# RWKV-7 scan: preparation products between state and update products, outputs behind the update, in thirds

### Which function is being tuned?

```python
def _wkv7_scan(r, decay, k, v, kk, a, s0, reverse):
    def step(state, inp):
        r_t, w_t, k_t, v_t, kk_t, a_t = inp
        sa = jnp.einsum('bhvk,bhk->bhv', state, -kk_t)
        state = (state * w_t[:, :, None, :]
                 + sa[..., None] * (kk_t * a_t)[:, :, None, :]
                 + v_t[..., None] * k_t[:, :, None, :])
        return state, jnp.einsum('bhvk,bhk->bhv', state, r_t)
...
    kk = heads(k * k_k.astype(f32))
    kk = kk / jnp.maximum(jnp.linalg.norm(kk, axis=-1, keepdims=True), 1e-12)
...
    for d, s0 in enumerate((s0_f, s0_b)):
        w_raw = w0[d] + jnp.tanh(wd[:, :, d]) @ w2[d]
        decay = jnp.exp(-jnp.exp(-jax.nn.softplus(-w_raw) - 0.5))
        a = jax.nn.sigmoid(a0[d] + ad[:, :, d] @ a2[d])
        k_d = heads(k * (1 + (a - 1) * k_a))
        y_d, s_d = _wkv7_scan(r_h, heads(decay), k_d, v_h, kk, heads(a),
                              s0.astype(f32), reverse=(d == 1))
        ys.append(y_d)
        bonuses.append(jnp.sum(r_h * k_d * r_k_h, axis=-1, keepdims=True) * v_h)
        finals.append(s_d)
```

### What does the change do?

- In a scan step the preparation products stand between the state and the update products, in place of the filler product; only step 0 and steps without a preparation product keep one (before: two in steps 0 to 3 and one in the others).
- The output products of both directions go to one PSUM bank of their own, state part first, behind the updates; the state products no longer wait for the output copies. A copy covers both heads (128 partitions), two per step instead of four.
- The update products of both directions share a bank and one signal.
- VectorE's and ScalarE's preparation over 1152 columns is cut into thirds of 384, in two slots per step, one between the addition and the new state; the `lora` products come in another order. The prefix scan works in place.
- The bonus sum leaves the preparation: two operations over 1152 columns (`kds`, `rkk`) go from it, and two come into `rw_pair` (`both`), whose results are summed by the product, six wide products instead of three.
- The final context states are copied out in steps 1 to 3 of the scan instead of at its end.
- In the front, the masks and both directions' first products come ahead of the first inversion, with four masked products between its parts instead of eight.

```diff
-PREP_PE = {1: ("ss_0", "a0_0"), 2: ("ss_1", "a0_1"), 3: ("ss_2", "a0_2"), 4: ("a1_0", ), 5: ("a1_1", ), 6: ("a1_2", ),
-           7: ("kk_0", ), 8: ("kk_1", ), 9: ("kk_2", ), 10: ("w0_0", ), 11: ("w0_1", ), 12: ("w0_2", ),
-           13: ("w1_0", ), 14: ("w1_1", ), 15: ("w1_2", )}
-PREP_ACT = {4: ("sqrt", ), 5: ("kda0", ), 7: ("kda1", )}
-PREP_DVE = {1: ("ss_0", ), 2: ("ss_1", ), 3: ("ss_2", ), 5: ("inv", "wide"), 6: ("kd0", ), 8: ("kk_0", "kd1"), 9: ("kk_1", ),
-            10: ("kk_2", ), 11: ("ak0", ), 12: ("ak1", ), 13: ("kds", ), 14: ("rkk", ), 15: ("scan0", ), 16: ("scan1", )}
+PREP_PE = {0: ("a0_0", ), 1: ("a0_1", ), 2: ("ss_0", "ss_1"), 3: ("ss_2", ), 4: ("a0_2", ), 5: ("w0_0", ), 6: ("w0_1", ),
+           7: ("kk_0", ), 8: ("kk_1", ), 9: ("kk_2", ), 10: ("w0_2", ), 11: ("a1_0", ), 12: ("a1_1", ), 13: ("a1_2", ),
+           14: ("w1_0", ), 15: ("w1_1", ), 16: ("w1_2", )}
+PREP_ACT = {2: ("kda0_0", ), 3: ("kda0_1", ), 4: ("sqrt", ), 6: ("kda0_2", ), 13: ("kda1_0", ), 14: ("kda1_1", ), 15: ("kda1_2", )}
+PREP_DVE = {3: (("ss_0", "ss_1"), ("kd0_0", )), 4: (("ss_2", ), ("kd0_1", )), 5: ((), ("inv", )), 6: (("wide", ), ()),
+            7: (("kd0_2", ), ("scan0_0", )), 8: (("kk_0", ), ("scan0_1", )), 9: (("kk_1", ), ()), 10: (("kk_2", ), ("ak0_0", )),
+            11: (("ak0_1", ), ("scan0_2", )), 12: (("ak0_2", ), ()), 13: (("ak1_0", ), ()), 14: (("kd1_0", ), ("ak1_1", )),
+            15: (("kd1_1", ), ("ak1_2", )), 16: (("kd1_2", ), ("scan1_0", )), 17: (("scan1_1", ), ("scan1_2", ))}
...
             elif name.startswith("kda"):
-                d = int(name[-1])
-                t.wait(act, f"a{d}_{NC - 1}")
-                t.did(name, act.activation(rw.bk[:, d, :, 1, :], by_chunk(rw.ai[d]), ACT.Identity, bias=self.par("one_ka"),
-                                           scale=self.par("k_a")))
+                d, c = int(name[3]), int(name[-1])
+                cs = slice(c * NCH // NC, (c + 1) * NCH // NC)
+                t.wait(act, f"a{d}_{c}")
+                t.did(name, act.activation(rw.bk[:, d, cs, 1, :], by_chunk(rw.ai[d])[:, cs], ACT.Identity,
+                                           bias=self.par("one_ka"), scale=self.par("k_a")))
...
+        for name in self.dve_names(i, slot):
+            kind, c = name.split("_") if "_" in name else (name, "0")
+            c, d = int(c), int(kind[-1]) if kind[-1].isdigit() else None
+            cols, cs = slice(c * CW, (c + 1) * CW), slice(c * NCH // NC, (c + 1) * NCH // NC)
...
-            elif name == "kds":
-                t.wait(dve, "kd1")
-                dve.wait_ge(self.z_in[0], 16)
-                self.pe_t.wait(dve, f"kk_{NC - 1}")
-                ins = dve.tensor_tensor(by_chunk(rw.sq[:, :]), rw.bk[:, 0, :, 1, :], rw.bk[:, 1, :, 1, :], ALU.add)
+            elif kind[:2] == "kd":
+                self.act_t.wait(dve, f"kda{d}_{c}")
+                ins = dve.tensor_tensor(rw.bk[:, d, cs, 1, :], rw.bk[:, d, cs, 1, :], by_chunk(rw.rkv[:, 1, :])[:, cs], ALU.mult)
+            elif kind[:2] == "ak":
+                t.wait(dve, f"kk_{c}")
+                self.act_t.wait(dve, f"a{d}_{c}")
+                ins = dve.tensor_tensor(rw.bk[:, d, cs, 0, :], by_chunk(rw.ai[d])[:, cs], by_chunk(rw.kk[:, :])[:, cs], ALU.mult)
             else:
-                t.wait(dve, "kds")
-                ins = dve.scalar_tensor_tensor(rw.sq[:, :], rw.sq[:, :], self.par("r_k"), rw.rkv[:, 0, :], ALU.mult, ALU.mult)
+                self.act_t.wait(dve, f"w{d}_{c}")
+                ins = dve.tensor_tensor_scan(reverse(rw.sw[d][:, cols], d), rw.reset[:, 0:CW], reverse(rw.sw[d][:, cols], d), 0.0,
+                                             ALU.mult, ALU.add)
...
-    jobs = many("n", 0, 0, NB) + many("g", 0, 0, 8) + many("n", 1, 0, NB) + many("g", 0, 8, G1) + many("v", 0, 0, NG)
+    jobs = many("n", 0, 0, NB) + many("n", 1, 0, NB) + many("g", 0, 0, G1) + many("v", 0, 0, NG)
...
+                sact_t.wait(sp, "st")
                 for d, key in enumerate(("state_f", "state_b")):
-                    sact_t.wait(sp, f"st{d}")
-                    sp.dma_start(io[key][0, 0, bass.ds(p * 2, 2), :, :].rearrange("h v k -> (h v) k"), rw.mp[:, d, :])\
+                    sp.dma_start(io[key][0, 0, bass.ds(p * 2, 2), :, :].rearrange("h v k -> (h v) k"), rw.m0[:, d, :])\
                       .then_inc(out_s, 16)
...
                         last = heads(out, q, lambda rows, h, c: at[rows, d, c, :], lambda rows, h, c: x[d][rows, c, :])
                     elif k in ("mean", "rkk"):
-                        if k == "mean":
-                            dve_t.wait(pe, "y")
-                        last = pe.matmul(out[:, 0:CW], sb["cst"][:, C_BLK:C_BLK + P], cols(y if k == "mean" else rw.sq, q),
-                                         start=True, stop=True)
+                        dve_t.wait(pe, "y" if k == "mean" else "rk1")
+                        for x_ in (y, ) if k == "mean" else (rw.sq, rw.kk):
+                            last = pe.matmul(out[:, 0:CW], sb["cst"][:, C_BLK:C_BLK + P], cols(x_, q),
...
                 def s_part(i, d):
                     c = order[d][i]
                     sdve_t.wait(pe, f"M{i - 1}_{d}" if i else "zero")
-                    if i:
-                        sact_t.wait(pe, f"Y{i - 1}_{d}")
                     for h in range(2):
                         last = pe.matmul(ps[0:HS, 2 * d + h, 0:HS], rw.ar[rows_of[h], d, 0, c * HS:(c + 1) * HS],
                                          old(i, d)[rows_of[h]], start=True, stop=True)
...
-                        last = pe.matmul(ps[rows_of[h], 4 + d, 0:HS], rw.bt[:, d, c, HS * h:HS * h + HS],
+                        last = pe.matmul(ps[rows_of[h], 4, d * HS:(d + 1) * HS], rw.bt[:, d, c, HS * h:HS * h + HS],
                                          rw.sv[:, d, h, c, :], start=True, stop=True)
-                    spe_t.did(f"M{i}_{d}", last)
-
-                def y_part(i, d):
-                    c = order[d][i]
-                    for h in range(2):
-                        pe.matmul(ps[rows_of[h], 2 * d + h, HS:2 * HS], rw.sv[:, d, h, c, :], rw.gr[:, d, h, c, HS:2 * HS],
-                                  start=True, stop=False)
-                    for h in range(2):
-                        last = pe.matmul(ps[rows_of[h], 2 * d + h, HS:2 * HS], old(i, d)[rows_of[h]],
-                                         rw.ar[rows_of[h], d, 1, c * HS:(c + 1) * HS], start=False, stop=True)
-                    spe_t.did(f"Y{i}_{d}", last)
+                    if d:
+                        spe_t.did(f"M{i}", last)
+
+                def y_part(i):
+                    if i:
+                        sact_t.wait(pe, "st" if i == NPC + 1 else f"Y{i - 1}")
+                    out = lambda d, h: ps[rows_of[h], 5, d * HS:(d + 1) * HS]
+                    for d in range(2):
+                        c = order[d][i]
+                        for h in range(2):
+                            pe.matmul(out(d, h), old(i, d)[rows_of[h]], rw.ar[rows_of[h], d, 1, c * HS:(c + 1) * HS],
+                                      start=d == 0, stop=False)
+                    for d in range(2):
+                        c = order[d][i]
+                        for h in range(2):
+                            last = pe.matmul(out(d, h), rw.sv[:, d, h, c, :], rw.gr[:, d, h, c, HS:2 * HS], start=False, stop=d == 1)
+                    spe_t.did(f"Y{i}", last)
 
                 for i in range(NCH):
                     for d in range(2):
                         s_part(i, d)
-                    keep_clock(pe, sb, ps[:, 4, P:3 * P], 2 * P, 2 if i < 4 else 1)
-                    for part in (m_part, y_part):
-                        for d in range(2):
-                            part(i, d)
-                    if more:
+                    if i == 0:
+                        keep_clock(pe, sb, ps[:, 4, P:3 * P], 2 * P)
+                    if more and prep.items(i):
                         prep.pe(pe, i)
-                for d in range(2):
-                    sact_t.wait(pe, f"Y{NCH - 1}_{d}")
-                    for h in range(2):
-                        last = pe.matmul(ps[rows_of[h], 2 * d + h, HS:2 * HS], rw.st[rows_of[h], d, :],
-                                         ident[rows_of[h], rows_of[h]], start=True, stop=True)
-                    spe_t.did(f"st{d}", last)
+                    else:
+                        keep_clock(pe, sb, ps[:, 4, P:3 * P], 2 * P)
+                    for d in range(2):
+                        m_part(i, d)
+                    if i == NPC + 1:
+                        sact_t.wait(pe, f"Y{NPC}")
+                        for h in range(2):
+                            for d in range(2):
+                                last = pe.matmul(ps[rows_of[h], 5, 2 * P + d * HS:2 * P + (d + 1) * HS], rw.st[rows_of[h], d, :],
+                                                 ident[rows_of[h], rows_of[h]], start=True, stop=True)
+                        spe_t.did("st", last)
```

(149 more changed lines are left out.)

1 line of the change is left out of this document (removed).

### What did one profiled run look like?

One profiled execution on the slowest core, in us unless ns is written; L12 is line 12 of the kernel. 1 busy time (PEld: TensorE's weight loads), 2 busy tenths in 40 slices (PEclk: granted clock), 3 DMA queues, 4 the chain that ended last, 5 costly groups with the idle time before them and its releaser, 6 DMA issues. The chain is left out here.

```text
span 3074.5 us, 51876 instructions
## 1 busy us (share of the span) xinstructions
PE 2724.1 (89%) x21246; PEld 2538.9 (83%) x21246; DVE 1361.7 (44%) x2639; ACT 761.6 (25%) x1503; POOL 100.1 (3%) x158
## 2 busy tenths in 40 slices
PE   4589999999999699967879696969699999999995
PEld 2289999999999699836566675759699999999995
DVE  1353334433333766126465647432633333333335
ACT  1231111111111411124444354320411111111112
POOL 0000000000000000000303021100000000000000
PEclk7699999999999799968989797989799999999997
DMA  8611111111110122322020212041211111111101
GB/s 343 244 48 46 44 41 41 43 46 41 41 34 7 50 87 87 112 110 62 28 61 34 61 36 61 11 159 28 62 42 41 41 41 41 42 49 46 41 7 62
DMA packets 213154, 193.66 MB, mean 63 GB/s; under 512 B 63859, under 2 KB 183454, under 8 KB 213022
## 3 DMA queue, kind: packets, MB, share of 16 engines
q1 hardware_dynamic: 212752, 191.65, 19.4%
q10 hardware_dynamic: 270, 0.09, 0.0%
HBM read 159.01 MB, written 32.70 MB: 62 GB/s over the span
## 5 line engine op out<-in xcount | busy, mean ns | idle before, releaser
L128 PE MATMUL ff_ps<-h_hi,ff_wlo 128*128 128x384 f32 x2112 | 711.0, 337 | 8.6 <-ACT ff_s L604 8.6
L129 PE MATMUL ff_ps<-h_lo,ff_whi 128*128 128x384 f32 x2112 | 709.7, 336 | 0.0
L130 PE MATMUL ff_ps<-h_hi,ff_whi 128*128 128x384 f32 x2112 | 709.4, 336 | 0.0
L128 PEld LDWEIGHTS ff_ps<-h_hi,ff_wlo 128*128 128x128 f32 x2112 | 400.3, 190 | 9.2 <-ACT ff_s L604 9.2
L652 DVE TENSOR_TENSOR ff_s<-ff_ps,ff_s 128x384 f32<-128x384 f32 x132 | 73.6, 558 | 752.8 <-PE ff_ps L130 751.4
L129 PEld LDWEIGHTS ff_ps<-h_lo,ff_whi 128*128 128x128 f32 x2112 | 400.0, 189 | 0.0
L130 PEld LDWEIGHTS ff_ps<-h_hi,ff_whi 128*128 128x128 f32 x2112 | 399.8, 189 | 0.0
L130 PE MATMUL ff_ps<-ff_uhi,ff_whi 128*128 128x384 f32 x1056 | 352.7, 334 | 0.0
L128 PE MATMUL ff_ps<-ff_uhi,ff_wlo 128*128 128x384 f32 x1056 | 352.7, 334 | 0.0
L129 PE MATMUL ff_ps<-ff_ulo,ff_whi 128*128 128x384 f32 x1056 | 352.7, 334 | 0.0
L604 ACT ACTIVATE ff_s<-ff_ps 128x384 f32<-128x384 f32 x132 | 65.0, 492 | 741.3 <-PE ff_ps L130 741.3
(11 more groups left out here) (285 smaller groups left out, 3344.9 us busy)
## 6 DMA issues: line engine op xcount, KB each, us to landing
md_w<-w_mod SPq DMA_DIRECT2D x9, 4096.0 KB, 24.5
ff_raw<-ffn_w_gate SPq DMA_DIRECT2D x44, 512.0 KB, 4.6
ff_raw<-ffn_w_up SPq DMA_DIRECT2D x44, 512.0 KB, 3.9
ff_raw<-ffn_w_down SPq DMA_DIRECT2D x44, 512.0 KB, 3.6
pj_raw<-w_in SPq DMA_DIRECT2D x19, 512.0 KB, 4.0
z_dram<-pj_zo SPq DMA_DIRECT2D x15, 576.0 KB, 2.9
rw_rkv<-z_dram SPq DMA_DIRECT2D x12, 576.0 KB, 6.2
x_dram<-x SPq DMA_DIRECT2D x1, 4608.0 KB, 21.9
```

The lines of the kernel that those rows point to most:

```text
L128: pe.matmul(out, w_lo, x_hi, start=start, stop=False)
L129: pe.matmul(out, w_hi, x_lo, start=False, stop=False)
L130: return pe.matmul(out, w_hi, x_hi, start=False, stop=stop)
```

### How fast was the old version?

| what | value |
|---|---|
| time, median of 3 | 3071.46 us (3070.11 to 3076.24) |
| the profiled execution | 3076.23 us, span 3074.5 us, mean granted TensorE clock 0.928 |
| busy: TensorE, its weight loads, VectorE, ScalarE, GpSimd | 2724.1, 2538.9, 1361.7, 761.6, 100.1 us |
| VectorE's wait for the diagonal blocks (line 1841, until the transfer) | 14.7 us in 4 times |
| 1360 to 1380 us (first preparation) | granted clock 0.50 |
| 1440 to 1460 us (block products, pair 0) | TensorE busy 19.34 of 20, VectorE 5.15, granted clock 1.00 |
| 1660 to 1680 us (scan, pair 1) | TensorE busy 20.00 of 20, VectorE 12.75, granted clock 1.00 |
| 1700 to 1720 us (front, pair 2) | TensorE busy 11.40 of 20, VectorE 13.97, granted clock 0.76 |

### What did the forecast say?

TensorE was taken as the limit in scan steps that also prepare the next pair. Gains of 39 + 12 + 12 + 6 + 3 less 10 gave 62 us, so 3009 us, 8 times in 10 between 2990 and 3037.

### Did it help?

The edit hardly moved the run time (-0.48%).

The kernel after takes 3058.86 us, median of 20 runs (3042.13 to 3082.15); the kernel before, over 20 runs, 3072.67 us (3065.2 to 3086.51). The ratio is 0.9952, 95% interval 0.9933 to 0.9972: faster by 0.5%, where 2% was forecast. An execution over 1.5% above the quickest of its kernel is left out of a ratio. The spread has grown: 40 us over the 20 runs, where the kernel before has 21 us, and the time goes with the mean granted clock of TensorE, from 3042.13 us at 0.919 to 3082.15 us at 0.903; executions of the kernel before lay at 0.928 to 0.935. The profiled execution took 3042.30 us (span 3040.5, clock 0.922), so it is one of the two quickest, and what follows explains 34 us of gain, not the 14 us of the medians.

The account below looks back on a forecast made before the run.

Parts of the forecast that it names:

- A step with preparation: Scan step that also prepares the next pair: 2.5 us instead of 3.13, the product moved into the filler's gap.
- Those scans: Scans with preparation, three of them: 2.65 us per step instead of 3.43, 13 us back each, 39 us in all.
- The last pair: Scan without preparation, 51.0 us for 17 steps: 2.3 us per step without the wait for output copies, 12 us less.
- The ends of the pairs: Last state copy to next pair: final states leave early, 2 us plus 1 for products and copies, 12 us over four pairs.
- The fronts: Masks and first products ahead of the inversion fill VectorE's wait for the transfer: 1.5 us less per pair, 6 in all.
- the bonus: Three more wide products per pair, 0.84 us each, in a stretch that TensorE fills: 10 us lost.
- The first preparation: Preparation before the first pair: two whole-width operations gone, 3 us less.
- The way in which the change would have made the kernel slower: Scans: single products block TensorE's queue, state products a microsecond later per step, loss about 20 us, 3080 us; slower 0.04.

### Why was the prediction wrong?

The forecast was a gain of 62 us, and the kernel gained 14 us by the medians of 20 runs (3072.7 to 3058.9). The main cause: in the scans of pairs 0 to 2 the change made TensorE's clock fall from 2.4 to 1.2 GHz for 34 to 38 us each, in the profiled execution, and that took back the whole gain of the shorter steps. With the clock kept up by two edits of a few lines, the weights of the next preparation loaded at the start of a pair and two filler products ahead of the preparation in steps 0 to 3, the same kernel took 3003.9 us, ratio 0.9785 (0.9768 to 0.9801) to the kernel before, instead of 3058.9 us, ratio 0.9952.

- **A step with preparation, forecast 2.5 us from the rows of the step before: right, at the full clock.** It measured 2.36 us there (1664.05 to 1666.41 in the trace after), 3.13 before. The reasoning on place held: the preparation product fills the gap in which TensorE had run a filler.
- **Those scans, forecast at 2.65 us per step and 39 us less in all: wrong, and the step that failed.** They took 178.1 us together, 175.3 before. Early in each scan a step lasted 4.07 us. The forecast counted the filler as time to be had for nothing and had no term for the clock, which stood at 1.00 in the scans before. With the clock kept, the three scans took 45.7 us each, 38 us less than before in all, which is the forecast's term.
- **What brought the clock down was two things.** First, the first preparation product of a scan moved ahead of the updates into step 0, before its weights had arrived: TensorE waited 1.80 us for the load (2.11 and 2.36 us in the other two scans) and the clock fell. In the kernel before, that one move alone, all fillers kept, made every one of four executions slower, by 24 to 104 us, ratio 1.0102 (1.0072 to 1.0132), with the clock at 1.2 GHz for 58 us of the first scan. With the loads early the changed kernel took 3025.6 us. Second, and this is inferred from where the clock fell, the head sums, matmuls of two columns, stood twelve in a row in step 2 and six in step 3, with no filler; before, steps 1 to 3 had six each and two fillers. With the weights early, the clock fell from 1.00 to 0.50 just there (1621 to 1622 us), with TensorE busy all the time. Putting fillers into steps 0 to 3 took 24.5 us off with the weights late and 21.7 us off with them early (3058.9 to 3034.4, and 3025.6 to 3003.9). No run moved or widened the head sums, so whether their shape matters, or only that nothing stood beside them, stays open. That the new order of a step holds too little work as a whole is ruled out: later in each scan of the changed kernel, from 1657 to 1684 us in pair 1, the clock stayed at 1.00 in steps without a filler.
- **The clock's two levels.** The Trainium skill, in "TensorE: Matmul & The Clock Gate", section "The HAM clock gate", has it that the throttled state is the default and that activity lifts it, at just two rates, half and full; the trace agrees on the two rates, with granted clocks of 0.50 and 1.00 and other values only in windows that hold a change, but not that activity was enough to lift it: with the one product moved in the kernel before, it stayed at 0.50 through 40 us in which TensorE was busy 40.00 us. The Trainium skill, in the section "HAM oscillation — how this bites in real kernels" of the same page, describes a kernel whose waits for DMA between short bursts of matmuls bring the clock down each time; the trace agrees in kind, with the 1.80 us wait for the weights in step 0 and the clock at 1.2 GHz behind it.
- **The last pair, forecast 12 us less: right.** Its scan went from 51.0 to 38.1 us, as the state products no longer wait for the output copies; 2.15 us per step in the middle of it.
- **The ends of the pairs, forecast 12 us less: right.** From the last state product to the next stage it is 22.8 us over four pairs, 35.4 before, with the final states leaving early; the parts of this were not measured apart.
- **The fronts, forecast 6 us less, and the bonus, 10 us more: too pessimistic.** Both lie between the start of a pair and its first state product, and that stretch shrank by 6.4 us over four pairs instead of growing by 4. The two were not measured apart, and the forecast left out a third thing there: in the fronts of pairs 1 to 3 the clock was at 1.2 GHz for 34 us each before and 21 to 24 us after. How much of the 6.4 us that gave is open. The first preparation gave 5.5 us, 3 had been forecast.
- **The way in which the change would have made the kernel slower** was put as products blocked in TensorE's queue behind VectorE and ScalarE, a microsecond in each step. A blocked product it was, but behind a DMA, once per scan, and the harm came through the clock: the waits were 1.80 to 2.36 us, while loading the weights early gave 33 us (3058.9 to 3025.6).

So with the clock kept the kernel was 67 us faster (3071.1 to 3003.9, on one chip), where the sum had been 62, though not term by term, as the fronts alone came out 10 us better than forecast. What stays open: the median of the changed kernel lies 17 us above its profiled execution, and its 20 runs had a mean clock of 0.903 to 0.922. That further low clock stood in the same scans is likely, since the mean clock of a run fell as its time rose, and the spread went from 40 us (20 runs) to 11 us (5 runs) with the two edits, but no trace of one of the slower executions shows where.

### What carries over to other kernels?

A filler product in a chain bound by latency may be what holds TensorE's clock: before it is dropped or replaced, look at what takes its place, and whether the operands of that are there yet. When a product is moved earlier, move the load of its operands first; here it was two loads of 64 KB that could go out nearly 90 us before the scan instead of 3 us, and that was worth 33 us. Read the granted clock beside every busy share, since a stretch that is 20 us busy of 20 can be work at half the rate.

### What was unexpected of the hardware?

- The clock fell with TensorE busy in every microsecond: in the changed kernel with the weights loaded early, at the end of twelve matmuls of 128x2 that took 1.71 us. Busy time as the profile counts it did not keep it up.
- Nor did it bring it back. In the kernel before with one product moved into step 0, it stayed at 0.50 for 58 and 51 us in two scans with TensorE busy all but 0.4 us of each. In the changed kernel with early weights it stayed low from 1621.6 us to the end of one scan and on into the next pair, 79 us in all, with TensorE busy 59.09 of the 60 us from 1622 to 1682, and for 24 and 27 us in the two other scans. In the profiled execution of the changed kernel it rose in all three scans (1503, 1657 and 1817 us) while the 128x128 products that spread the norms were running in steps 7 to 9 (1495.5 to 1504.3, 1653.3 to 1660.3 and 1814.7 to 1821.3 us). With early weights the scan that stayed low to its end had passed through these products (1642.4 to 1651.8 us) without a rise. So nothing in the traces tells when a low stretch ends, and its length may be partly chance, and with it the time of the kernel: 40 us between the quickest and the slowest of 20 runs.
- A wait of 1.80 us in step 0 was followed at once by the fall. In the changed kernel with the preparation products put back behind the outputs the wait was 0.80 us in the same scan, and the clock held for 9 us more, past the narrow products of step 2, and fell 2 us after them.
